# Gated delta rule: the recurrence multiplies the keys with the state first and the inverse second, and no product forms w

**Trace summary.** How to read it: one execution, slowest core, us unless ns; L and a number is a source line. 1 busy time by engine, 2 the same in 40 slices (tenths; PEclk the granted TensorE clock), 3 DMA queues, 4 the chain that set the end, 5 groups by cost and what they waited for, 6 DMA issues and landing times.

```text
span 1456.7 us, 24342 instructions
## 1 busy us (share of the span) xinstructions
PE 1421.3 (98%) x9400; PEld 1146.4 (79%) x9400; DVE 559.7 (38%) x1054; ACT 578.8 (40%) x989; POOL 555.0 (38%) x270
## 2 busy tenths in 40 slices
PE   6989999999999999999999999999999999999998
PEld 5867777777777888888888887777788888888887
DVE  3555666667644322220122224774322221122210
ACT  5634554454435333232322335775334232223221
POOL 4533323223321444444443444122345444433432
PEclk9999999999999999999999999999999999999999
DMA  6422111111111332323232232111232323422232
GB/s 234 131 73 88 45 59 44 45 59 59 52 45 33 105 116 87 100 80 120 91 101 92 74 115 96 59 43 50 70 115 92 110 69 99 130 84 96 73 95 78
DMA packets 39230, 124.15 MB, mean 85 GB/s; under 512 B 4192, under 2 KB 5472, under 8 KB 39136
## 3 DMA queue, kind: packets, MB, share of 16 engines
q1 hardware_dynamic: 38976, 122.55, 26.5%
q10 hardware_dynamic: 160, 0.26, 0.1%
HBM read 120.44 MB, written 2.10 MB: 84 GB/s over the span
## 4 chain that ended last, share of the span: by engine, by line
PE 91%; DVE 4%; ACT 2%; issue 1%; DMA 0%; DVEq 0%; SPq 0%; ACTq 0%
PE bank L621 77%; ACT ws L1250 1%; DVE ws L1718 1%; PE bank L947 1%; DVE ws L1715 1%; PE bank L818 1%; PE bank L975 1%; DVE act_lo L1715 1%; PE bank L795 1%; PE bank L1182 1%; PE bank L633 1%; PE bank L1206 1%; PE bank L864 1%; PE bank L1193 1%; PE bank L838 0%
## 5 line engine op out<-in xcount | busy, mean ns | idle before, releaser
L563 POOL TENSOR_TENSOR w_lo<-w_raw,w_hi 128x1024 fp32r<-128x1024 f32 (+1 forms) x250 | 534.0, 2152 | 772.8 <-ACT w_hi L1250 772.8
L621 PE MATMUL bank<-act_hi,w_hi 128*128 128x512 f32 (+1 forms) x1776 | 709.4, 399 | 7.5 <-DVE act_lo L1715 2.6
L621 PE MATMUL bank<-act_hi,w_lo 128*128 128x512 f32 (+1 forms) x1776 | 680.6, 383 | 0.0
L621 PE MATMUL bank<-act_lo,w_hi 128*128 128x512 f32 (+1 forms) x1776 | 680.1, 383 | 0.0
L621 PEld LDWEIGHTS bank<-act_hi,w_hi 128*128 128x128 f32 x1776 | 335.4, 189 | 75.1 <-issue 7.3
L621 PEld LDWEIGHTS bank<-act_hi,w_lo 128*128 128x128 f32 x1776 | 335.2, 189 | 65.8
L621 PEld LDWEIGHTS bank<-act_lo,w_hi 128*128 128x128 f32 x1776 | 336.0, 189 | 58.3 <-issue 2.9
L1250 ACT ACTIVATE w_hi<-w_raw 128x1024 fp32r<-128x1024 f32 (+1 forms) x250 | 230.7, 953 | 92.7 <-PE bank L621 90.6
L1709 DVE TENSOR_TENSOR ws<-bank,ws 128x512 f32<-128x512 f32 x110 | 75.9, 691 | 333.9 <-PE bank L621 323.6
L1250 ACT ACTIVATE ws<-ws 128x512 f32<-128x512 f32 (+2 forms) x128 | 83.0, 650 | 156.5 <-DVE ws L1709 111.7
L2050 DVE TENSOR_TENSOR xT<-xT,bank 128x512 f32<-128x512 f32 (+1 forms) x48 | 33.0, 687 | 258.7 <-PE bank L621 258.7
(11 more groups left out here) (178 smaller groups left out, 968.7 us busy)
## 6 DMA issues: line engine op xcount, KB each, us to landing
w_raw<-w_stream SPq DMA_DIRECT2D x154, 512.0 KB, 3.3
w_raw<-w_out SPq DMA_DIRECT2D x32, 384.0 KB, 3.1
w_raw<-w_down SPq DMA_DIRECT2D x32, 384.0 KB, 3.1
w_raw<-w_down SPq DMA_DIRECT2D x32, 320.0 KB, 3.1
ws<-x_in SPq DMA_DIRECT2D x1, 2048.0 KB, 8.3
ws<-mem_in SPq DMA_DIRECT2D x2, 512.0 KB, 4.5
out<-ws SPq DMA_DIRECT2D x1, 1024.0 KB, 4.2
out<-ws SPq DMA_DIRECT2D x1, 768.0 KB, 3.6
```

Source lines behind the costliest of these rows:

```text
L563: nc.gpsimd.tensor_tensor(w_lo[:, s, 0:width * P], w_raw[:, s, 0:width * P], w_hi[:, s, 0:width * P].bitcast(F32), ALU.subtract).then_inc( ...
L621: mm = nc.tensor.matmul(acc, wt[:, c % RING, wsl], at[:, act0(k0 + k), off:off + n], start=(start and k == 0 and m == 0), stop=(stop and k ...
```

**Starting point.**

- time, median of 3 runs: 1459.05 us (1458.96 to 1459.29)
- the profiled execution: 1458.45 us, span 1456.7 us
- TensorE busy over the span: 1421.3 us (98%)
- VectorE / ScalarE / GpSimd busy: 559.7 / 578.8 / 555.0 us
- TensorE busy from 154 to 430 us (delta stage): 274.30 of 276.00 us
- VectorE busy there: 181.56 us
- ScalarE / GpSimd busy there: 130.05 / 82.79 us
- granted TensorE clock there: 1.00
- one piece of projection (385.20 to 385.89 us): 0.69 us
- one tap of the convolution on VectorE (389.02 us): 0.73 us
- split of the keys' squares on VectorE (387.71 us): 0.68 us
- GpSimd's 128x512 product of exp(g) and the queries: 1.28 us

**Task.**

```python
def gated_delta_rule(q, k, v, g, beta):
    ...
    g = jnp.cumsum(g, axis=-1)
    ...
    k_beta = k * beta[..., None]
    v_beta = v * beta[..., None]
    m = jnp.where(strict, jnp.einsum('bhncd,bhnsd->bhncs', k_beta, k) * decay, 0.0)
    t_inv = lax.linalg.triangular_solve(eye + m, ...)
    u = t_inv @ v_beta
    w = t_inv @ (k_beta * jnp.exp(g)[..., None])
    attn_intra = jnp.where(tril, jnp.einsum('bhncd,bhnsd->bhncs', q, k) * decay, 0.0)
    q_dec = q * jnp.exp(g)[..., None]
    k_dec = k * jnp.exp(g[..., -1:] - g)[..., None]
    g_last = jnp.exp(g[..., -1])

    def step(state, inp):
        qd, kd, u_c, w_c, a_c, gl = inp
        v_new = u_c - jnp.einsum('bhcd,bhde->bhce', w_c, state)
        o = jnp.einsum('bhcd,bhde->bhce', qd, state) + jnp.einsum('bhcs,bhse->bhce', a_c, v_new)
        state = state * gl[..., None, None] + jnp.einsum('bhcd,bhce->bhde', kd, v_new)
        return state, o
    ...
```

**Change tried.** Before, w is formed ahead of the recurrence, and a step adds ZZ'·VB and w·state in one accumulator. After, a step first multiplies the decayed keys (KBG) with the state, VectorE subtracts the result from the values (VB) in place, and one product with the inverse gives the new values. KBG is now made by GpSimd from the keys times beta (PM, transposed) and exp(g) (EG); VectorE made it before from the transposed keys. The pieces of projection, the sums of the keys' squares and the value transposes are placed at other points, and VectorE's taps stand after the state update.

```diff
@@ -411,7 +411,7 @@
         raw_values = ws[:, KR, MEM_LEN:]
 
 
-        BETA, GG, GCUM, GL, EDEC, NBEG, TMP1, TMP2 = range(8)
+        BETA, GG, GCUM, GL, EDEC, _, TMP1, TMP2 = range(8)
 
         def dn(i):
             return dn_s[:, i, :].rearrange("p (h t) -> p h t", h=DN_HEADS)
@@ -579,6 +579,10 @@
 
             def delta(h, following):
                 pool.wait_ge(S.eg_done, h + 1)
+                pool.wait_ge(S.kb_done, h + 1)
+                if due(h):
+                    pool.wait_ge(S.x_mm, (NT - 1) * h)
+                nc.gpsimd.tensor_tensor(w(KBG), w(PM), w(EG), ALU.mult).then_inc(S.kbg_done, 1)
                 pool.wait_ge(S.c_ready, 2 * h + 1)
                 nc.gpsimd.tensor_tensor(w(EG), w(EG), w(CQ), ALU.mult).then_inc(S.qd_done, 1)
                 if due(h):
@@ -835,29 +839,25 @@
                 pe.wait_ge(S.y_done, Y_PER_HEAD * (h + 1))
                 pe.wait_ge(S.kbg_done, h + 1)
                 for t in range(NT):
-                    mm = nc.tensor.matmul(bank[:, D[2], t * P:(t + 1) * P], tt(KBG, t), tt(ZZ, t), start=True, stop=True)
-                mm.then_inc(S.nw_mm, 1)
-
-                for t in range(NT):
                     n = NT * h + t
                     if due(n):
                         pe.wait_ge(S.v_done, n)
-                    v_acc = bank[:, D[3], 0:P]
-                    mm = nc.tensor.matmul(v_acc, tt(ZZ, t), tt(VB, t), start=True, stop=(t == 0))
                     if t:
-                        if t < NT - 1:
-                            fill(23 + 2 * t, 24 + 2 * t)
-                        elif h + 1 < DN_HEADS:
-                            key_sums_dn(h + 1)
-                        pe.wait_ge(S.nw_done, h + 1)
                         pe.wait_ge(S.s_done, 3 * h + t)
-                        mm = nc.tensor.matmul(v_acc, tt(MM, t), state[:], start=False, stop=True)
-                    mm.then_inc(S.v_mm, 1)
+                        nc.tensor.matmul(bank[:, D[2], 0:P], tt(KBG, t), state[:], start=True, stop=True
+                                         ).then_inc(S.x_mm, 1)
+                        fill(*((26, 27), (29, 30), (31, 32))[t - 1])
+                        pe.wait_ge(S.x_done, 3 * h + t)
+                    nc.tensor.matmul(bank[:, D[3], 0:P], tt(ZZ, t), tt(VB, t), start=True, stop=True
+                                     ).then_inc(S.v_mm, 1)
                     o_acc = bank[:, D[5], t * P:(t + 1) * P]
                     pe.wait_ge(S.qd_done, h + 1)
                     if t:
                         nc.tensor.matmul(o_acc, state[:], tt(EG, t), start=True, stop=False)
-                    fill(min(24 + 2 * t, 29), min(25 + 2 * t, 30))
+                    if t < NT - 1:
+                        fill(24 + 3 * t, 25 + 3 * t)
+                    elif h + 1 < DN_HEADS:
+                        value_transposes(h + 1)
                     pe.wait_ge(S.v_done, n + 1)
                     if t < NT - 1:
 
@@ -865,10 +865,11 @@
                                          start=True, stop=True).then_inc(S.s_mm, 1)
                     pe.wait_ge(S.at_done, h + 1)
                     mm = nc.tensor.matmul(o_acc, ws[:, E0, t * P:(t + 1) * P], tt(AT, t), start=(t == 0), stop=True)
+                    if t < NT - 2:
+                        fill(25 + 3 * t, 26 + 3 * t)
+                    elif t == NT - 2 and h + 1 < DN_HEADS:
+                        key_sums_dn(h + 1)
                 mm.then_inc(S.o_done, 1)
-                fill(30, 32)
-                if h + 1 < DN_HEADS:
-                    value_transposes(h + 1)
 
             def last_output_sums():
 
@@ -1375,7 +1376,6 @@
             act.wait_ge(S.ba_dve, 7)
             a(dn_s[:, GL, :], bank[:, D[2], 0:32], ACT.Exp).then_inc(S.ba_act, 1)
             a(dn(EDEC), dn(TMP1), ACT.Exp).then_inc(S.ba_act, 1)
-            a(dn(TMP2), dn(GCUM), ACT.Exp).then_inc(S.ba_act, 1)
 
             def silu_qk(h):
                 act.wait_ge(S.acc_free, TILE0["dn"] + 4 * h + 2)
@@ -1485,7 +1485,7 @@
                 u = layer * MEM_HEADS + j
                 act.wait_ge(S.acc_free, TILE0[f"mq{layer}"] + j + 1)
                 if u == 0:
-                    act.wait_ge(S.nw_mm, DN_HEADS)
+                    act.wait_ge(S.x_mm, (NT - 1) * DN_HEADS)
                 if due(u):
                     act.wait_ge(S.mq_ss, u)
                 a(w(SQ_Q[layer]), w(RAW_Q[layer][j]), ACT.Square).then_inc(S.mq_sq, 1)
@@ -1846,10 +1846,9 @@
             cp(dn_s[:, GCUM, :], bank[:, D[1], 0:32]).then_inc(S.ba_dve, 1)
             dve.wait_ge(S.ba_dve, 6)
             sub(dn_s[:, TMP1, :], bank[:, D[2], 0:32], dn_s[:, GCUM, :]).then_inc(S.ba_dve, 1)
-            dve.wait_ge(S.ba_act, 7)
-            stt(dn(NBEG), dn(BETA), -1.0, dn(TMP2), ALU.mult, ALU.mult).then_inc(S.ba_dve, 1)
+            dve.wait_ge(S.ba_act, 6)
             V.tensor_scalar(dn(TMP1), dn(GCUM), -1.0, None, ALU.mult).then_inc(S.ba_dve, 1)
-            dve.wait_ge(S.ba_dve, 9)
+            dve.wait_ge(S.ba_dve, 8)
 
             def normed_k(h):
                 dve.wait_ge(S.rr_done, 2 * h + 2)
@@ -1902,12 +1901,13 @@
                 if due(h):
                     o_finish(h - 1)
                 dve.wait_ge(S.ktr_done, h + 1)
-                mul(w4(KBG), psum4(D[5]), dn_bcast(NBEG, h)).then_inc(S.kbg_done, 1)
                 mul(w4(KDEC), psum4(D[5]), dn_bcast(EDEC, h)).then_inc(S.kdec_done, 1)
                 fill(0, 1)
                 for k in range(1, LEVELS):
                     n = (LEVELS - 1) * h + k
                     dve.wait_ge(S.p_mm, n)
+                    if k == 1:
+                        dve.wait_ge(S.kbg_done, h + 1)
                     if k < LEVELS - 2:
                         mul(per_tile(w(PM)[:, 0:P]), per_tile(psum(D[3], P)), small(SMALL_LEVEL0 + k)
                             ).then_inc(S.p_done, 1)
@@ -1940,14 +1940,14 @@
                         fill(1, k - 2)
                 dve.wait_ge(S.gg_done, 2 * h + 2)
                 mul(w(AT), psum(D[0]), w(DD)).then_inc(S.at_done, 1)
-                dve.wait_ge(S.nw_mm, h + 1)
-                cp(w(MM), psum(D[2])).then_inc(S.nw_done, 1)
                 for t in range(NT):
+                    if t:
+                        dve.wait_ge(S.x_mm, 3 * h + t)
+                        sub(tt(VB, t), tt(VB, t), bank[:, D[2], 0:P]).then_inc(S.x_done, 1)
                     dve.wait_ge(S.v_mm, NT * h + t + 1)
                     cp(tt(E0, t), bank[:, D[3], 0:P]).then_inc(S.v_done, 1)
                     if t == NT - 1:
                         break
-                    fill(2, t + 1)
                     dve.wait_ge(S.s_mm, 3 * h + t + 1)
                     if t == 0:
                         cp(state[:], bank[:, D[4], 0:P]).then_inc(S.s_done, 1)
@@ -1957,6 +1957,7 @@
                             ).then_inc(S.s_done, 1)
                     if following and t == 1:
                         split_k(h + 1)
+                    fill(2, t + 1)
                 squares_ = psum(D[0]) if following else w(E1)
                 dve.wait_ge(S.osq, 2 * h + 1)
                 dve.wait_ge(S.q_sq, h + 1)
```

More of the change, by code:

```diff
@@ L236, in yoco_kernel @@
             tz_done = sem("tz_done")
-            nw_mm = sem("nw_mm")
-            nw_done = sem("nw_done")
+            x_mm = sem("x_mm")
+            x_done = sem("x_done")
             v_mm = sem("v_mm")
```

**Effect.** New time over old: 1.0050, so close to no change.

The changed kernel takes 1466.34 us (median of 5 runs, 1465.41 to 1467.79); the kernel before, 1459.07 us (1458.96 to 1459.67). The ratio is 1.0050, with a 95% interval of 1.0039 to 1.0062: slower by 7.3 us, or 0.5%.

The account below looks back on a forecast made before the run. The prediction took the delta stage as bound by TensorE, with hardly any idle time. From 1459 us, -9.9 for removed products, +13.3 for lost cover and +4 for step waits gave 1466.5 us, range 1460 to 1472 us.

Parts of the forecast that it names:

- The removed products: Ahead of the recurrence: dropping w's four products saves 1.01 us and a VectorE wait about 0.23 us per head, -9.9 us.
- The lost cover of the handover: Last output product to next key transposes: 1.82 us of TensorE work stops covering the chain; with table load, +13.3 us.
- ScalarE's later table load: In the chain behind a head's last output product: loading the table later adds perhaps 0.1 us per head.
- Waits inside the steps: Third and last recurrence steps: VectorE's added subtraction leaves 0.5 to 0.6 us of wait together, +4 us over seven heads.
- Taken together per head: Each of seven heads: lost cover 1.9 us and step waits 0.57 us, less 1.24 us saved, +1.2 us.
- The last head: Eighth head: counted with the full saving of 1.24 us, while lost cover was counted for seven heads only.
- The other side: Handover chain's VectorE part starts earlier or steps wait for nothing: about 1450 us; chance of faster by over 0.2%, 0.12.
- GpSimd's added multiplication: Multiplication of the keys on GpSimd, 1.28 us: claimed to have far more time than it needs.

**Why the prediction was right in sum, and where its terms missed.**

**The main cause.** The change took 8 us of products off TensorE and lost more by waits, because each step of the recurrence now holds one more trip from TensorE to VectorE and back, and the filling work that covers it was taken from another wait. Two pieces of projection and the value transposes, 1.82 us of TensorE work per head, stood behind a head's last output product and covered the chain from there to the next head's key transposes: ScalarE's squares, then VectorE's addition, copy, gain and key normalisation. The change moved them into the steps of the recurrence. The chain takes 3.82 us (3.96 us before), and TensorE's wait before the key transposes rose from 0.25 us to 1.94 us in seven heads, 11.8 us in all. With only the places moved (of this work and of VectorE's taps), and the old products, the kernel took 1471.6 us against 1459.1 us; there the new products gave back 5.3 us (1466.3 us). With the changed kernel's chain shortened by one VectorE operation it took 1462.3 us instead of 1466.3 us.

**The new steps need the cover.** Each later step has a new leg: product with the state, subtraction on VectorE, product with the inverse. From the start of the product with the state to the end of the subtraction it is 0.71 us (387.95 to 388.66 us). With the new products and all of TensorE's filling work at its old places the kernel took 1467.4 us, 8.3 us more than with the old products: the handover waited as little as before, but TensorE waited before 24 of the products with the state, and before 15 of those with the inverse. There is a fixed amount of filling work, and both places want it. Only these two placings were run; whether a third, or the subtraction ahead of VectorE's taps, would make the new products a gain is open.

**The removed products.** The prediction took 1.01 us per head for the four products and 0.23 us for a wait that VectorE's copy of w had caused, 9.9 us in eight heads. The trace shows 1.27 us in the seventh head, and with four such products put back the kernel took 8.5 us more (1.07 us per head). This term was right.

**The lost cover of the handover** (from a head's last output product to the next head's key transposes). The prediction said that 1.82 us of work leave the shadow of the chain and that ScalarE's later table load adds 0.1 us: 1.9 us per head and 13.3 us in all. Measured: 1.69 us and 11.8 us. The mechanism was right, the size a little too high, because the chain became 0.14 us shorter instead of longer. The table load does hold the chain, by more than forecast: it now ends 0.2 us after the last output product, and ScalarE's squares begin 0.01 us after it, 0.61 us from the start of that product. Before, the load ended first and this took 0.42 us:

```profile
390.44 1.28 ACT L1457 ACT_TABLE_LOAD   x1
...
391.80 0.38 PE L867 MATMUL bank<-ws 128*128 128x128 f32 x2
...
392.83 0.70 DVE L1963 TENSOR_TENSOR bank<-bank,ws 128x512 f32<-128x512 f32 x1 [1.45 <-ACT bank L1250]
...
393.17 0.39 PE L621 MATMUL bank<-act_hi,w_lo 128*128 128x512 f32 x1
...
393.60 0.69 DVE L1718 COPY ws<-bank 128x512 f32<-128x512 f32 x1
```

Two steps became shorter, which the prediction had not seen. VectorE's copy reads the tile whose last projection product ended at 393.56 us before; now that piece comes earlier, and from the addition's start to the copy's it is 0.60 instead of 0.77 us. And from the start of the key normalisation to the key transposes it is 0.73 instead of 0.89 us.

**Waits inside the steps.** Forecast 0.5 to 0.6 us per head, 4 us in all, in the third step and the last. Measured beyond the usual 0.23 us from the start of one product to the next: 0.22 us (heads 1 and 7) to 0.32 us (heads 2 to 6) before the third step's product with the inverse, and in heads 2 to 6 another 0.11 us before the last step's product with the state, 2.6 us in seven heads. VectorE does the split and the tap ahead of the third step's subtraction, as foreseen, but the starts of split, tap and subtraction lie 0.60 and 0.66 us apart where the prediction counted whole durations of 0.68 and 0.73 us. The timeline of the changed kernel, the third head's two waits and then the seventh head's third step:

```profile
231.85 0.30 PEld L851 LDWEIGHTS bank<-ws 128*128 128x128 f32 x2 [0.60 <-DVE ws L1712]
...
234.09 0.30 PEld L847 LDWEIGHTS bank<-state,ws 128*128 128x128 f32 x2 [0.36 <-issue]
...
390.69 0.68 DVE L1712 TENSOR_TENSOR act_lo<-bank,act_hi 128x512 fp32r<-128x512 f32 x1
...
391.29 0.74 DVE L1715 SCALAR_TENSOR_TENSOR ws<-bank,cols,ws 128x510 f32<-128x510 f32 x1
...
391.83 0.40 PE L625 MATMUL bank<-act_hi,w_lo 128*128 128x512 f32 x1
391.95 0.28 DVE L1712 TENSOR_TENSOR ws<-ws,bank 128x128 f32<-128x128 f32 x1
392.28 0.30 PEld L851 LDWEIGHTS bank<-ws 128*128 128x128 f32 x2 [0.49 <-DVE ws L1712]
```

The Trainium skill (Perfetto Trace Analysis, "DVE / Act Engine Instruction (TENSOR_ADD, Activation, etc)") says that the reported end of a VectorE operation is when its writes have been acknowledged, and that the next one may begin to fetch its data before that. Durations in a row can then overlap, and the trace agrees: each of these starts 0.08 us before the one ahead is reported as ended.

**Taken together per head.** Forecast +1.2 us. From the first head's key transposes to the eighth's, seven heads take 280.03 us (120.11 to 400.14) against 274.10 us (121.66 to 395.76): +0.85 us per head, +5.9 us in all, where 8.6 us were forecast (1.9 and 0.57 less 1.24, times seven). The terms as measured, 1.69 and 0.37 less 1.27, give +0.79 us. The first head's key transposes, before and then after:

```profile
121.66 0.42 PEld L633 LDWEIGHTS bank<-sq_c,ws 128*128 128x128 f32 x4 [0.25 <-DVE ws L1709]
```

```profile
120.11 0.42 PEld L637 LDWEIGHTS bank<-sq_c,ws 128*128 128x128 f32 x4 [0.24 <-DVE ws L1709]
```

**The last head: this step failed.** The prediction gave the eighth head the full saving, -1.24 us, as if it lost no cover. From the first product ahead of its steps (of w before, with the inverse after) to the first output projection it took 16.49 us (425.26 to 441.75) instead of 14.41 us (420.96 to 435.37): +2.1 us. Before:

```profile
420.96 1.09 PEld L838 LDWEIGHTS bank<-ws 128*128 128x128 f32 x8
...
435.37 0.58 PE L621 MATMUL bank<-act_hi,w_hi 128*128 128x512 f32 x1
```

After:

```profile
425.26 0.42 PEld L851 LDWEIGHTS bank<-ws 128*128 128x128 f32 x2
...
433.71 0.46 PE L847 MATMUL bank<-state,ws 128*128 128x128 f32 x2 [0.31 <-DVE state L1715]
...
441.75 0.58 PE L625 MATMUL bank<-act_hi,w_hi 128*128 128x512 f32 x1
```

This head, too, had two pieces of projection behind its last output product, which covered the chain to the sums of its squares; with them moved TensorE waited 0.83 us there, and 0.31 and 0.16 us in the last step, where this head has no key sums or value transposes as filler. For the products that followed, the granted clock was about half, which cost 1.7 us. So the last head came out 3.3 us worse than forecast and the other seven together 2.7 us better. The two misses cancelled, and the forecast of 1466.5 us met 1466.3 us more closely than its terms deserve. What is left of the two profiled spans' difference cancels as well. The changed kernel reaches the first head's key transposes 1.5 us earlier, and 1.3 us of this are there in the first 24 us (the same projection product starts at 21.70 instead of 23.05 us). It loses 1.4 us between 896 and 905 us, where its granted clock fell as well: 0.60 from 902 to 906 us, against 1.00 before.

**The other side.** The prediction's strongest way to a faster kernel was that the steps would wait for nothing or the chain would start its VectorE part earlier, 1450 us. No run came near it; the best, with VectorE's copy done ahead of the squares, took 1462.3 us. GpSimd's added multiplication (1.28 us) delayed nothing: no wait of TensorE or VectorE from 150 to 430 us names GpSimd.

**What to carry to other kernels.**

Work of other stages that is threaded through a chain is a stock, and each piece can cover one wait only: before moving a piece, read what waits behind its old place, down to the idle time of the next instruction that depends on it, and do so for the last turn of the loop as well, which has less filler than the others. Fewer products can lose when the new order adds a round trip between two engines to every step of a recurrence. And a long serial chain at a handover is worth shortening by itself: taking out one copy that could run earlier gave back 0.6 us per head.

**What was not expected of the hardware.**

The granted clock of TensorE fell in the stretch behind the last head's wait. The windows of the changed kernel (us, then busy us and instructions of PE, PEld, DVE, ACT and POOL, then clock, DMA share and GB/s) and two groups of its timeline:

```profile
437.00:439.00 2.00, 1.42 (x2) 0.83 (x3) 1.78 (x3) 0.26 (x2) 0.00 (x0) 0.64 0.00 0
439.00:441.00 2.00, 2.00 (x5) 1.28 (x4) 0.00 (x0) 1.27 (x3) 0.00 (x0) 0.51 0.00 0
```

```profile
437.58 2.07 PE L877 MATMUL bank<-ws,sq_c 128*128 128x512 f32 x2 [0.83 <-DVE ws L1964]
...
439.45 2.65 PE L948 MATMUL bank<-kmem,ws 128*128 128x256 f32 x8
```

The same two groups before:

```profile
432.88 1.10 PE L876 MATMUL bank<-ws,sq_c 128*128 128x512 f32 x2
...
433.83 1.89 PE L947 MATMUL bank<-kmem,ws 128*128 128x256 f32 x8
```

A granted clock of 0.51 is the lower of TensorE's two levels, 1.2 instead of 2.4 GHz. Before, the clock was 1.00 there, so the two groups took 1.7 us more in the changed kernel. Ahead of the fall TensorE had waited 0.31 and 0.16 us in the last step, done four small products of sums (output width 1), then waited 0.83 us. With the old products and the new places the same stretch waited 0.63 us and kept its clock, 1.13 and 1.89 us; with VectorE's copy done ahead of the squares it waited 0.83 us and lost it (1.26 and 3.48 us). The Trainium skill (TensorE: Matmul & The Clock Gate, "Part 1: The HAM clock gate") describes a gate with just these two levels that follows how busy TensorE has been; the trace agrees on the levels. The waits of 1.6 to 1.9 us at the seven other handovers did not lower the clock: the stretch from 150 to 422 us has 1.00 throughout.

A wait alone does not decide it. Near 900 us both kernels wait 2.3 us for ScalarE ahead of the same two products, and only the changed kernel's clock fell there. Before, then after, then the window after:

```profile
895.64 1.12 PE L1152 MATMUL bank<-ws,sq_c 128*128 128x512 f32 x2 [2.29 <-ACT ws L1250]
```

```profile
901.96 2.08 PE L1153 MATMUL bank<-ws,sq_c 128*128 128x512 f32 x2 [2.31 <-ACT ws L1251]
```

```profile
902.00:906.00 4.00, 4.00 (x9) 2.55 (x10) 0.55 (x1) 1.32 (x2) 0.00 (x0) 0.60 0.00 0
```

So it is not shown that the wait of 0.83 us made the clock fall, nor that it falls in every execution of the changed kernel; one execution was profiled.
